# A decoder layer on eight cores: 26 weight conversions issued in another stage

## What was changed

Three constants change: how many conversions each sliding-window step hands out (from the third on), how many each MoBA step (from the second on), and how many each step of the gate loop.

```diff
@@ swa_q_jobs
             if p >= 2:
-                convert(5)
+                convert(3)
@@ moba_jobs
             if p >= 1:
-                convert(10)
+                convert(8)
@@ gpsimd, gate loop
             load_gate(e, c)
-            m = 2
+            m = 3
             while m > 0 and todo:
```

## What the kernel has to compute

```python
h = rms_norm(x, g_mix)
proj = h @ w_in                      # (4, 2048, 8448)
qa, ka, va, qb, kb, vb, gate_a, gate_b = jnp.split(proj, cuts, axis=-1)
...
y_a = swa_attention(qa, ka, va, sinks).reshape(B, S, SWA_Q_DIM) @ w_up_swa
y_b = moba_attention(qb, kb, vb).reshape(B, S, MOBA_DIM) @ w_up_moba
merged = jax.nn.sigmoid(gate_a) * y_a + jax.nn.sigmoid(gate_b) * y_b
x = x + merged @ w_out
h = rms_norm(x, g_ffn)
x = x + hierarchical_moe(h, w_router_group, w_router_expert, w_gate_e, w_up_e, w_down_e)
```

## Baseline

| what | value |
|---|---|
| time, median of 3 runs | 1826.21 us (1819.56 to 1827.13) |
| the profiled execution | 1822.96 us; span 1821.1 us on the slowest core |
| spans of the 8 cores | 1800.6 to 1821.1 us |
| TensorE matmul busy, whole span | 1594.5 us (88%) |
| the chain that ended last | PE 70%, DVE 15%, issue 7%, ACT 5%, DMA 2% |
| TensorE busy, 300 to 800 us (attention) | 87 to 92 of each 100 us |
| TensorE busy, 850 to 1050 us (gates) | 49.7 of each 50 us |
| DMA share, 100 to 700 us | 0.90 to 1.01 |
| DMA share, 800 to 1050 us | 0.77 to 0.86 |
| half a gate step (L1119, in the chain) | 10.36 us from start to start |
| conversions `wbf<-wexp` issued in 300 to 760 us | 54, median 76.7 us from issue to landing |

### Profiler output for the unedited kernel

The page is one execution under the profiler, slowest core; times in us unless marked ns, Lnnn a source line. Parts: engine busy times, 40 slices in busy tenths (PEclk is TensorE's granted clock), DMA queues, the critical chain, the costliest instruction groups (busy, mean ns, idle before and its releaser), DMA issues.

```text
span 1821.1 us, 29556 instructions; the slowest of 8 cores (1800.6 to 1821.1 us)
## 1 busy us (share of the span) xinstructions
PE 1594.5 (88%) x11083; PEld 1033.5 (57%) x11198; DVE 776.7 (43%) x1169; ACT 690.5 (38%) x1156; POOL 143.4 (8%) x282
## 2 busy tenths in 40 slices
PE   1777888899999898899999999997689898998995
PEld 1443455556655665544444448887566666666762
DVE  2754444343333233221121212344436765774675
ACT  3765556555565556711111110233222323323221
POOL 0010202002002100011111000001010010010100
PEclk9998899999999999999999999998799999999998
DMA  9669997997999998768878827235399698797996
GB/s 243 205 99 116 115 118 94 106 120 95 117 113 115 117 117 100 179 115 133 128 116 130 133 39 247 87 116 116 56 226 237 157 212 212 174 224 173 217 238 214
DMA packets 57649, 266.96 MB, mean 147 GB/s; under 512 B 10656, under 2 KB 10912, under 8 KB 49376
## 3 DMA queue, kind: packets, MB, share of 16 engines
q0 software_dynamic: 27168, 152.06, 60.2%
q1 hardware_dynamic: 30336, 112.92, 18.8%
HBM read 408.61 MB, written 73.40 MB: 265 GB/s over the span
## 4 chain that ended last, share of the span: by engine, by line
PE 70%; DVE 15%; issue 7%; ACT 5%; DMA 2%; SPq 1%; DVEq 0%; ACTq 0%; another core or an unknown queue 0%
PE psum L992 12%; PE psum L1119 12%; DVE arena L1757 7%; PE psum L1222 7%; PE psum L1139 6%; PE psum L1125 6%; PE psum L1235 6%; PE psum L1004 6%; PE psum L1099 3%; PE psum L1072 2%; DVE arena L1720 2%; PE psum L1188 2%; PE psum L1159 2%; ACT arena L1322 2%; SPq L1888 1%
## 5 line engine op out<-in xcount | busy, mean ns | idle before, releaser
L992 PE MATMUL psum<-arena 128*128 128x512 bf16 x1031 | 268.4, 396 | 7.5 <-issue 3.4
L1222 PE MATMUL psum<-arena 128*128 128x256 bf16 x2048 | 246.3, 275 | 3.4 <-issue 3.1
L1222 PEld LDWEIGHTS psum<-arena 128*128 128x128 bf16 x2048 | 201.7, 99 | 54.3 <-issue 4.4
L1119 PE MATMUL psum<-arena 128*128 128x512 bf16 x1001 | 224.7, 379 | 1.2
L1362 ACT ACTIVATE arena<-psum 128x512 bf16<-128x512 f32 x320 | 174.2, 571 | 83.1 <-PE psum L1072 66.4
L1119 PEld LDWEIGHTS psum<-arena 128*128 128x128 bf16 x1024 | 100.2, 98 | 120.6
L992 PEld LDWEIGHTS psum<-arena 128*128 128x128 bf16 x1072 | 104.8, 101 | 110.9 <-issue 27.7
L1757 DVE TENSOR_TENSOR arena<-psum,arena 128x1024 f32<-128x1024 f32 x128 | 153.4, 1221 | 6.8 <-DVE arena L1757 0.6
L1517 DVE SCALAR_TENSOR_TENSOR arena<-psum,arena 64x512 bf16<-64x512 f32 (+1 forms) x121 | 90.6, 749 | 147.6 <-ACT arena L1331 146.9
L1235 PE MATMUL psum<-arena 128*128 128x512 bf16 x496 | 120.2, 392 | 22.0 <-DVE arena L1740 7.7
L1446 ACT ACTIVATE arena<-psum,arena 64x512 bf16<-64x512 f32 x128 | 87.3, 682 | 126.1 <-PE psum L1235 125.3
(11 more groups left out here) (164 smaller groups left out, 1811.0 us busy)
## 6 DMA issues: line engine op xcount, KB each, us to landing
wbf<-wexp POOLq DMA_DIRECT2D x108, 512.0 KB, 43.4
arena<-wbf SPq DMA_DIRECT2D x108, 512.0 KB, 11.3
arena<-wexp POOLq DMA_DIRECT2D x84, 512.0 KB, 10.5
arena<-win POOLq DMA_DIRECT2D x58, 512.0 KB, 10.3
arena<-xs SPq DMA_DIRECT2D x24, 1024.0 KB, 8.3
arena<-wobf SPq DMA_DIRECT2D x18, 1024.0 KB, 5.8
wobf<-wo POOLq DMA_DIRECT2D x8, 1024.0 KB, 64.0
arena<-wup POOLq DMA_DIRECT2D x16, 512.0 KB, 13.0
```

Of the source, the lines that this page charges most:

```text
L992: r = e.matmul(PS(s["bank"], 0, s["width"]), lhsT=wslot[slot][:, k, :], rhs=rhs, start=(k == 0), stop=(k == 15))
L1119: r = e.matmul(PS(bank), lhsT=wt[:, k, :], rhs=hTo[:, k, tl:tl + 512], start=(k == 0), stop=(k == 15))
L1222: r = e.matmul(PS(bank, f * 256, f * 256 + 256), lhsT=Wv[:, k, :], rhs=X[:, k, e4 * 256:(e4 + 1) * 256], start=(k == 0), stop=(k == 15))
```

## Expected

The prediction took TensorE to bound the kernel where the change acts. Its terms, 0 us for attention, 1 for the gate stage and 2 for the output projection, summed to 3 us: 1829 us, range 1815 to 1842 us.

## Measured

The edit cost 3.2% of the run time.

The changed kernel takes 1880.37 us (median of 4 runs) against 1823.55 us for the kernel before: a ratio of 1.0321, 95% interval 1.0298 to 1.0344, so it is slower by about 58.5 us (0.0321 x 1823.55); the two medians differ by 56.8 us. The profiled execution took 1882.05 us; its slowest core was core 2 with a span of 1880.4 us. All eight cores are longer, 1867.5 to 1880.4 us.

A forecast was written before the change was run, and what follows sets the result against it.

The forecast's parts named there:

- nothing is gained in attention: Attention stages: the 26 conversions leaving them were hidden there, so the gain was taken as 0 us.
- A third makes 20.2 us of 20.7: it just fits: Gate stage: at about 3.3 us per conversion, a third fills the software queue to 20.2 us of a 20.7 us step.
- the 0 to 3 us of waiting in the gate stage: Gate stage: TensorE's expected wait for transfers with three conversions per step, 0 to 3 us.
- the dearer case of the prediction: Gate stage: at 4.4 us per conversion the queue falls behind about 0.6 us a step, 8 us over 14 steps.
- I put 0 to 5 us there: Output projection: conversions behind the gate loop end between 1104 and 1118 us, overlapping its weight loads; 0 to 5 us.
- The strongest way to a slower kernel: Gate loads late for half the steps, about 6 us, and output weights delayed 8 us by conversions behind the stage: 1840 us.

## Afterwards

### Why the prediction was wrong

The prediction was no change worth the name, 1829 us. The kernel became 3.2% slower, by 57 to 59 us. The main cause: with three conversions per gate step in place of two, the six transfers of a step took 23.7 us, while TensorE needs 20.7 us for the step, so the gate stage lasted 361 to 365 us in place of 328. And the queue then still held conversions when the output projection began: its weights came 23 us late, and it lasted 175 to 178 us in place of 151. Nothing of the loss is in the attention stages.

**What held: nothing is gained in attention.** With the lighter attention stages kept, two conversions per gate step and the remaining 22 left out, the kernel took 1817.21 us against 1817.24 us (ratio 0.999, 0.9977 to 1.0002). The transfers had been hidden under TensorE; full DMA engines that nobody waited for cost nothing there.

**First step that failed: "A third makes 20.2 us of 20.7: it just fits", and with it the 0 to 3 us of waiting in the gate stage.** The sum took a busy share of 81.7% as 16.9 us of work in a step of 20.7 us, and added 3.3 us for a conversion, from the distance at which the existing transfers land. A step with six transfers took 23.7 us, so the third conversion cost about 7 us (23.7 - 16.9). Even the dearer case of the prediction, 4.4 us, was too cheap. Each step's loads then queue behind the conversions of the step before and come up to 4.1 us late: 23.5 to 33.1 us of waiting on the eight cores, where there was none. With the eight conversions behind the gate loop left out, this part alone makes the kernel slower by a ratio of 1.0147, about 27 us (29 by the medians). Three per step in the otherwise unchanged kernel, for the same 24 conversions, cost 14 to 16 us: it is the rate per step that costs.

**Why the price was wrong.** A busy share of 0.82 was read as a fifth of the engines' throughput being free. But a core moved 126 GB/s at a share of 0.82 in the kernel before and only 131 to 133 GB/s at 1.0 in the kernel after. The throughput is shared between cores: when only the odd cores issued three conversions they moved 146 to 148 GB/s and waited 1 to 3 us, while the even cores' engines were busy 0.93 to 0.95 instead of 0.75 to 0.82 with nearly the same bytes (126 to 129 GB/s; 125 to 127 before). One core's spare time was the other's speed, and the change takes it from all eight at once. The Trainium skill, page "HBM Reference", section "Specifications (TRN2)", says that two cores share a memory domain of about 716 GB/s. An estimate in device-memory bytes follows (a load reads 1.05 MB, a conversion reads 1.05 MB and writes 0.52 MB, so a byte counted in the rates above stands for 2.5 bytes with six transfers a step and for 2.4 with five). Two cores come to about 660 GB/s after the change (132 x 2.5 x 2), and one odd and one even core to about 672 GB/s with the odd cores alone at three (147 x 2.5 + 127 x 2.4), where the kernel before needed about 605 (126 x 2.4 x 2). The first two are nearly the same sum and near that figure. The runs show that something is shared between cores; that it is the memory is this estimate, and no run here tells the memory from another shared path.

**Second step that failed: "I put 0 to 5 us there" for the conversions behind the stage.** They were taken to end between 1104 and 1118 us, next to the loads of output weights, which start with the stage. The queue carried the backlog of the gate stage too: it drained at about 1166 us, 30 us after the gate stage had ended. And in that time the two queues moved packets one for one, 33 KB for a conversion and 8 KB for a load, so the loads ran at 0.19 MB per 4 us in place of 1.20 MB. TensorE stood still for 23.0 us, and its granted clock was lower (0.76 over 1150 to 1200 us). Leaving out just these eight conversions took the kernel from a ratio of 1.0321 to 1.0147: about 31 us (22 to 40; 28 by the medians), so about half of the loss.

The strongest way to a slower kernel that the prediction named, late gate loads and delayed output weights, was the right mechanism; it was sized at 6 us and 8 us where about 27 and 31 us were measured, so its 1840 us was 40 us short.

### What to carry to other kernels

Price transfers by what a stretch achieves when the queue is full, not by the idle share of one that is not, and price all of them so, not only the added one. The kernel before shows the price: 119 GB/s at a DMA share of 1.01 between 600 and 700 us, nearly all conversions, is 4.4 us for the 0.52 MB of one. As an estimate made afterwards, three at 4.4 us and the loads at what the prediction's sum leaves for them, 16.9 - 2 x 3.3 = 10.3 us, make 23.5 us a step, and 23.7 us was measured. Also ask whether all cores will want the idle share together. Background transfers belong where nothing waits on their queue: here the attention stages hid them for nothing, while TensorE's full gate stage with a 20.7 us deadline per step could not. What is left in a queue at a stage's end was paid here by the next stage's first loads, though these were on another queue, and dearly, since the packets of the backlog were four times as large.

### What was not expected of the hardware

- A DMA busy share says little of what is still free. A core moved 126 GB/s at 0.82, 131 to 133 GB/s at 1.0, 146 to 148 GB/s at 1.0 when half the cores hold back.
- Two queues on the same DMA engines moved equal numbers of packets: 23 each in 4 us, but 0.36 MB of conversions (with twice that read) against 0.19 MB of loads. A 1 MB load that had taken 5.9 us took 30.7 us.
